# Scratch tensors of a projection pass laid out as they are stored

**Profiler page.** How to read it: one execution, slowest core, us unless ns; L and a number is a source line. 1 busy time by engine, 2 the same in 40 slices (tenths; PEclk the granted TensorE clock), 3 DMA queues, 4 the chain that set the end, 5 groups by cost and what they waited for, 6 DMA issues and landing times.

```text
span 2750.2 us, 49101 instructions; the slowest of 8 cores (2725.0 to 2750.2 us)
## 1 busy us (share of the span) xinstructions
PE 2602.0 (95%) x16288; PEld 1457.1 (53%) x16288; DVE 948.7 (34%) x2319; ACT 1699.7 (62%) x1892; POOL 87.6 (3%) x183
## 2 busy tenths in 40 slices
PE   7999898977999999999999999999979989999998
PEld 3554454433444444434434343433358868888887
DVE  4766573145543333213223030300014462233222
ACT  4444441135788888898898989899924433333222
POOL 0000000010100000000000000000000000000000
PEclk9999999989999999999999999999989999999999
DMA  8899987845433222202200000000163443011100
GB/s 229 224 239 239 242 222 175 196 73 80 69 57 50 51 49 43 48 15 42 37 9 15 9 15 10 6 5 5 69 226 100 131 138 124 32 40 42 45 16 32
DMA packets 218574, 237.06 MB, mean 86 GB/s; under 512 B 110544, under 2 KB 193616, under 8 KB 209216
## 3 DMA queue, kind: packets, MB, share of 16 engines
q1 hardware_dynamic: 189200, 169.91, 21.9%
q0 software_dynamic: 29056, 63.85, 12.4%
q10 hardware_dynamic: 80, 0.16, 0.0%
HBM read 223.22 MB, written 73.20 MB: 108 GB/s over the span
## 4 chain that ended last, share of the span: by engine, by line
PE 82%; DMA 6%; DVE 5%; SPq 3%; issue 3%; ACT 1%; DVEq 0%; POOL 0%; ACTq 0%; POOLq 0%
PE psS L1010 21%; PE psO L1029 19%; PE pG L1404 5%; PE pZ L1427 4%; PE pU L1427 4%; PE pG L1318 4%; PE psS L1012 3%; DMA xq<-xb 3%; PE pU L1404 3%; PE p_v L599 2%; PE pZ L1343 2%; PE pU L1330 2%; SPq L407 2%; PE p_vcn L570 1%; PE p_st L550 1%
## 5 line engine op out<-in xcount | busy, mean ns | idle before, releaser
L963 ACT ACTIVATE PT<-psS 128x1024 bf16<-128x1024 f32 x1216 | 1169.2, 1012 | 165.5 <-PE psS L1012 139.4
L1010 PE MATMUL psS<-QA,KT 127*128 127x512 bf16 (+1 forms) x2176 | 667.6, 378 | 2.7 <-ACT PT L963 1.6
L1029 PE MATMUL psO<-PT,VAf 128*128 128x512 bf16 x2176 | 648.5, 379 | 7.3 <-DVE OT L1151 6.4
L1151 DVE CAST OT<-psO 65x512 bf16<-65x512 f32 x128 | 87.9, 687 | 809.4 <-PE psO L1029 790.3
L1029 PEld LDWEIGHTS psO<-PT,VAf 128*128 128x128 bf16 x2176 | 211.3, 98 | 270.1 <-issue 16.5
L1010 PEld LDWEIGHTS psS<-QA,KT 127*128 127x128 bf16 (+1 forms) x2176 | 153.3, 96 | 352.7 <-issue 317.8
L498 DVE SCALAR_TENSOR_TENSOR uTw<-xq,gn,rs 128x512 bf16<-128x512 f32 x256 | 172.5, 747 | 131.7 <-ACT rs L463 123.1
L454 ACT ACTIVATE WQ<-xq 128x2048 bf16<-128x2048 f32 x64 | 121.3, 1909 | 118.7 <-DMA xq<-xb 118.6
L1593 DVE TENSOR_TENSOR GH<-yT 128x512 bf16<-128x512 bf16 x128 | 54.2, 424 | 316.4 <-ACT yT L1509 316.4
L1404 PE MATMUL pG<-u,W1m 128*128 128x256 bf16 x1376 | 158.6, 273 | 0.0
L1012 PE MATMUL psS<-uTw,ident 128*128 128x512 bf16 x384 | 148.5, 387 | 0.0
(11 more groups left out here) (221 smaller groups left out, 2882.4 us busy)
## 6 DMA issues: line engine op xcount, KB each, us to landing
xq<-xb SPq DMA_DIRECT2D x64, 1024.0 KB, 11.1
w_d<-w_m POOLq DMA_DIRECT2D x64, 256.0 KB, 4.5
xoE<-xT_own SPq DMA_DIRECT2D x8, 1024.0 KB, 6.3
W1m<-w_d POOLq DMA_DIRECT2D x2, 4096.0 KB, 22.0
ht_d<-xoE SPq DMA_DIRECT2D x8, 1024.0 KB, 5.4
KT<-w_d POOLq DMA_DIRECT2D x2, 4096.0 KB, 13.8
QA<-qn_d SPq DMA_DIRECT2D x88, 64.0 KB, 2.4
xoE<-ht_d SPq DMA_DIRECT2D x5, 1024.0 KB, 5.7
```

What stands on the lines that cost most here:

```text
L963: ACT.activation(probs(ps, pi), psS[q % 2][:, 0:ps.width(pi), :].rearrange("p a c -> p (a c)"), AF.Exp).then_inc(exp_done, 1)
L1010: mm = PE.matmul(psS[q % 2][:, h2, :], lhsT, rhs, start=True, stop=not biased)
L1029: mm = PE.matmul(psO[ps.idx % 2][:], v, pr[:, h2 * 512:(h2 + 1) * 512], start=(i == 0), stop=(i == ps.n - 1))
L1151: DVE.tensor_copy(OT[ps.idx % NOT][0:65, :], psO[ps.idx % 2][0:65, :]).then_inc(evacuated, 1)
```

**Starting point.**

| what | value |
|---|---|
| median time | 2753.74 us |
| the profiled execution: its own span on the slowest core | 2750.2 us |
| spans of the 8 cores | 2725.0 to 2750.2 us |
| busy share of TensorE, VectorE, ScalarE | 95%, 34%, 62% |
| projection pass | 0 to 449 us |
| compression stage (queries, then compression) | 449 to 568 us |
| DMA packets, whole span | 218574, of which 110544 under 512 bytes |
| DMA queue of SyncE, 0 to 620 us | 84320 packets, 105.31 MB, 61.1% of 16 engines |
| DMA queue of GpSimd, 0 to 620 us | 11984 packets, 20.58 MB, 20.5% of 16 engines |
| DMA share in slices of the first 69 us each | 8, 8, 9, 9, 8, 7, 8, 4, 5 tenths |
| a 1 MB half of an input block, issue to landing | 11.1 us (median of 64) |
| store of 128 tokens' normalized input, 256 KB | 13.2 us (median of 16) |
| longest waits of TensorE, 20 to 449 us | 19.6 us in 10 for the squares |

**Reference program.**

```python
u = rms_norm(h, norm_mix_pre[l])
(q_n, kc_n, vc_n, ks_n, vs_n, kw_n, vw_n, g_n,
 q_s, k_s, v_s, gate_a, gate_b) = jnp.split(u @ w_in[l], IN_OFFSETS, axis=-1)
kc = compress_kv(kvr(kc_n), cmp_pos_k[l], cmp_w1_k[l], cmp_w2_k[l])
vc = compress_kv(kvr(vc_n), cmp_pos_v[l], cmp_w1_v[l], cmp_w2_v[l])
o_a = nsa_attention(q_n, kc, vc, kvr(ks_n), kvr(vs_n), kvr(kw_n), kvr(vw_n), g_n, bias_nsa)
o_b = swa_sink_attention(q_s, k_s, v_s, attn_sinks[l], bias_swa)
y = jax.nn.sigmoid(gate_a) * (o_a @ w_up_nsa[l]) + jax.nn.sigmoid(gate_b) * (o_b @ w_up_swa[l])
h = h + rms_norm(y @ w_out[l], norm_mix_post[l])
u = rms_norm(h, norm_mlp_pre[l])
f = jnp.square(jax.nn.relu(u @ w_mlp_in[l])) @ w_mlp_out[l]
h = h + rms_norm(f, norm_mlp_post[l])

def compress_kv(kv, pos, w1, w2):      # blocks of 32 tokens, one every 16
    ...
    return jax.nn.gelu(flat @ w1) @ w2
```

**Modification.** kcnT, vcnT and uo_d are laid out in the order in which the buffers hold them; each partition's part of a store is one run. The normalized input uT is held as token tile, feature chunk, token instead of feature chunk, token, and every matmul that reads it takes a view. The core's own keys (window and sliding) go into one buffer and one store, and so do its own values. The indicator rows grow from 63 to 64. The compression stage reads kcnT and vcnT in the order in which it uses them, in 16 loads for each group of keys and 20 for each of values. Its readers are adapted.

```diff
-    indic = inp("indic", [63, S], BF16)
+    indic = inp("indic", [64, S], BF16)
...
-    kcnT = scratch("kcnT", [128, 16, 1024])
-    vcnT = scratch("vcnT", [128, 16, 1024])
+    kcnT = scratch("kcnT", [128, 8, 16, 128])
+    vcnT = scratch("vcnT", [128, 9, 16, 128])
...
-    uo_d = scratch("uo_d", [128, 8, 2048])
+    uo_d = scratch("uo_d", [128, 16, 8, 128])
...
-    kw_d = scratch("kw_d", [64, 16, 2, 640])
-    vw_d = scratch("vw_d", [128, 16, 5, 2, 65])
-    k2_d = scratch("k2_d", [64, 16, 2, 256])
-    v2_d = scratch("v2_d", [128, 16, 2, 2, 65])
+    ko_d = scratch("ko_d", [128, 16, 896])
+    vo_d = scratch("vo_d", [128, 16, 910])
...
-        uq = [x[:].rearrange("p k n -> p (k n)").bitcast(BF16).rearrange("p (k n) -> p k n", k=8) for x in xq]
+        uq = [x[:].rearrange("p k n -> p (k n)").bitcast(BF16).rearrange("p (j k n) -> p j k n", j=8, k=8) for x in xq]
...
-                mm = PE.matmul(p_q[:], WQ[hp // 4][:, kc, 128 * (hp % 4):128 * (hp % 4) + 128], uq[ob // 2][:, kc, 512 * (ob % 2):512 * (ob % 2) + 512],
+                mm = PE.matmul(p_q[:], WQ[hp // 4][:, kc, 128 * (hp % 4):128 * (hp % 4) + 128], uq[ob // 2][:, 4 * (ob % 2):4 * (ob % 2) + 4, kc, :],
...
-            uT = [uTw[:, 4096 * i:4096 * i + 4096].rearrange("p (k n) -> p k n", k=8) for i in range(2)]
+            uT = [uTw[:, 4096 * i:4096 * i + 4096].rearrange("p (t k n) -> p t k n", t=4, k=8) for i in range(2)]
...
-            kst = [sbA(f"kst{i}", [128, 640], BF16) for i in range(2)]
-            k2st = [sbA(f"k2st{i}", [128, 256], BF16) for i in range(2)]
-            vst = [sbA(f"vst{i}", [128, 5, 2, 65], BF16) for i in range(2)]
-            v2st = [sbA(f"v2st{i}", [128, 2, 2, 65], BF16) for i in range(2)]
+            kst = [sbA(f"kst{i}", [128, 896], BF16) for i in range(2)]
+            vst = [sbA(f"vst{i}", [128, 7, 2, 65], BF16) for i in range(2)]
...
-                    return 2 * (tb // 4) + 1, 128 * (tb // 4), tb % 4
+                    return 2 * (tb // 4) + 1, tb // 4, tb % 4
                 m = (tb + 2) // 4
-                return 2 * m, max(0, 128 * m - 64), tb - max(0, 4 * m - 2)
+                return 2 * m, m, tb - max(0, 4 * m - 2)
...
-                            use, n0, place = group(i, tb)
+                            use, m, place = group(i, tb)
                             nn = 32 * place + 32
                             SP.wait_ge(stg_done, 2 * tb + i + 1)
-                            SP.dma_start(out=(kcnT, vcnT)[i].ap()[:, :, n0:n0 + nn], in_=stg[use % 3][:, :, 0:nn]).then_inc(stg_out[use % 3], 16)
+                            SP.dma_start(out=(kcnT, vcnT)[i].ap()[:, m, :, 0:nn], in_=stg[use % 3][:, :, 0:nn]).then_inc(stg_out[use % 3], 16)
...
-                        for g in range(2):
-                            SP.dma_start(out=kw_d.ap()[:, j, g, :], in_=kst[b][64 * g:64 * g + 64, :]).then_inc(own_out[b], 16)
-                            SP.dma_start(out=k2_d.ap()[:, j, g, :], in_=k2st[b][64 * g:64 * g + 64, :]).then_inc(own_out[b], 16)
-                        SP.dma_start(out=vw_d.ap()[:, j], in_=vst[b][:]).then_inc(own_out[b], 16)
-                        SP.dma_start(out=v2_d.ap()[:, j], in_=v2st[b][:]).then_inc(own_out[b], 16)
+                        SP.dma_start(out=ko_d.ap()[:, j], in_=kst[b][:]).then_inc(own_out[b], 16)
+                        SP.dma_start(out=vo_d.ap()[:, j], in_=vst[b][:].rearrange("p t g e -> p (t g e)")).then_inc(own_out[b], 16)
...
-                        SP.dma_start(out=uo_d.ap()[:, :, j * 128:(j + 1) * 128], in_=uT[1][:, :, 384:512]).then_inc(uo_out, 16)
+                        SP.dma_start(out=uo_d.ap()[:, j], in_=uT[1][:, 3]).then_inc(uo_out, 16)
...
-                        SP.dma_start(out=KT[64:127, g, cut], in_=indic.ap()[:, cut]).then_inc(indic_in, 16)
+                        SP.dma_start(out=KT[64:128, g, cut], in_=indic.ap()[:, cut]).then_inc(indic_in, 16)
...
-                        SP.dma_start(out=uq[0], in_=uo_d.ap()[:, :, 0:1024]).then_inc(uq_in[0], 16)
+                        SP.dma_start(out=uq[0], in_=uo_d.ap()[:, 0:8]).then_inc(uq_in[0], 16)
                     if tb == 31:
                         SP.wait_ge(uo_out, 16 * 16)
-                        SP.dma_start(out=uq[1], in_=uo_d.ap()[:, :, 1024:2048]).then_inc(uq_in[1], 16)
+                        SP.dma_start(out=uq[1], in_=uo_d.ap()[:, 8:16]).then_inc(uq_in[1], 16)
...
-                        DVE.scalar_tensor_tensor(uT[s][:, kc, :], xt[s][:, kc, :], gn[:, 0, kc:kc + 1], rs[s][:],
+                        DVE.scalar_tensor_tensor(uT[s][:, :, kc, :], xt[s][:, kc, :].rearrange("p (t n) -> p t n", t=4), gn[:, 0, kc:kc + 1],
+                                                 rs[s][:].rearrange("p (t n) -> p t n", t=4),
...
-                        DVE.tensor_copy(k2st[b][:], p_kcn[:, 0:256]).then_inc(k2_copied, 1)
+                        DVE.tensor_copy(kst[b][:, 640:896], p_kcn[:, 0:256]).then_inc(k2_copied, 1)
...
-                            mm = PE.matmul(pp[:], WK[:, kc, 128 * i:128 * i + 128], u[:, kc, :], start=(kc == 0), stop=(kc == 7))
+                            mm = PE.matmul(pp[:], WK[:, kc, 128 * i:128 * i + 128], u[:, :, kc, :], start=(kc == 0), stop=(kc == 7))
...
-                    c0 = 384 if s == 0 else 0
+                    t0 = 3 if s == 0 else 0
                     for kc in range(8):
-                        mm = PE.matmul(p_w[:, 0:512 - c0], WW[:, kc, 0:128], u[:, kc, c0:512], start=(kc == 0), stop=(kc == 7))
+                        mm = PE.matmul(p_w[:, 0:512 - 128 * t0], WW[:, kc, 0:128], u[:, t0:4, kc, :], start=(kc == 0), stop=(kc == 7))
...
-                            mm = PE.matmul(pv, u[:, kc, 128 * t4:128 * t4 + 128], WV[:, kc, 0:w], start=(kc == 0), stop=(kc == 7))
+                            mm = PE.matmul(pv, u[:, t4, kc, :], WV[:, kc, 0:w], start=(kc == 0), stop=(kc == 7))
...
-                src = (kcnT, vcnT)[kv].ap()[64 * g:64 * g + 64].rearrange("p (ul b) n -> p b ul n", b=2)
+                src = (kcnT, vcnT)[kv].ap()[64 * g:64 * g + 64].rearrange("p m (ul b) n -> p m b ul n", b=2)
                 for b in range(2):
-                    POOL.dma_start(out=X2[i][64 * b:64 * b + 64], in_=src[:, b]).then_inc(x2_in[i], 16)
+                    dst = X2[i][64 * b:64 * b + 64]
+                    if kv == 0:
+                        for ul in range(8):
+                            POOL.dma_start(out=dst[:, ul].rearrange("p (m n) -> p m n", n=128), in_=src[:, :, b, ul]).then_inc(x2_in[i], 16)
+                    else:
+                        for ul in range(8):
+                            POOL.dma_start(out=dst[:, ul, 64:960].rearrange("p (m n) -> p m n", n=128), in_=src[:, 1:8, b, ul]).then_inc(x2_in[i], 16)
+                        POOL.dma_start(out=dst[:, :, 0:64], in_=src[:, 0, b, :, 0:64]).then_inc(x2_in[i], 16)
+                        POOL.dma_start(out=dst[:, :, 960:1024], in_=src[:, 8, b, :, 0:64]).then_inc(x2_in[i], 16)
...
-                    PE.wait_ge(x2_in[i], 32)
+                    PE.wait_ge(x2_in[i], (256, 320)[kv])
...
-                eng.dma_start(out=KWj[j % 2][0:64], in_=kw_d.ap()[:, j]).then_inc(win_in[j % 2], 16)
+                eng.dma_start(out=KWj[j % 2][0:64], in_=ko_d.ap()[:, j, 0:640].rearrange("(g d) n -> d g n", g=2)).then_inc(win_in[j % 2], 16)
...
-                    SP.dma_start(out=VWj[j % 2][:, 0:650], in_=vw_d.ap()[:, j].rearrange("p t g e -> p (t g e)")).then_inc(win_in[j % 2], 16)
+                    SP.dma_start(out=VWj[j % 2][:, 0:650], in_=vo_d.ap()[:, j, 0:650]).then_inc(win_in[j % 2], 16)
 
                 def swa_load(j):
                     p = j % 2
-                    SP.dma_start(out=K2j[p][0:64], in_=k2_d.ap()[:, j]).then_inc(swa_in[p], 16)
+                    SP.dma_start(out=K2j[p][0:64], in_=ko_d.ap()[:, j, 640:896].rearrange("(g d) n -> d g n", g=2)).then_inc(swa_in[p], 16)
                     SP.dma_start(out=QS[p][0:64].rearrange("p g (r q) -> p (g r) q", r=4),
                                  in_=qs_d.ap().rearrange("(r d) t -> d r t", d=64)[:, :, 128 * j:128 * j + 128]).then_inc(swa_in[p], 16)
-                    SP.dma_start(out=V2j[p][:, 0:260], in_=v2_d.ap()[:, j].rearrange("p t g e -> p (t g e)")).then_inc(swa_in[p], 16)
+                    SP.dma_start(out=V2j[p][:, 0:260], in_=vo_d.ap()[:, j, 650:910]).then_inc(swa_in[p], 16)
...
-                        SP.dma_start(out=uE0, in_=uo_d.ap()[:, :, 0:EB]).then_inc(uE0_in, 16)
+                        SP.dma_start(out=uE0, in_=uo_d.ap()[:, 0:2]).then_inc(uE0_in, 16)
...
-                    SP.dma_start(out=uE[eb % 2][:], in_=uo_d.ap()[:, :, cols(eb)]).then_inc(uE_in[eb % 2], 16)
+                    SP.dma_start(out=uE[eb % 2][:], in_=uo_d.ap()[:, 2 * eb:2 * eb + 2]).then_inc(uE_in[eb % 2], 16)
...
-                            mm = PE.matmul(pG[n % 2][:, a, :], Wg[:, kc, a, fc * 128:(fc + 1) * 128], uE[eb % 2][:, kc, :],
```

(23 more changed lines are left out.)

**After the run.** Change in run time: -0.67%.

The kernel after takes 2737.76 us in the median, against 2755.68 us for the kernel before beside it: a ratio of 0.9933, 95% interval 0.9919 to 0.9948. Its profiled execution spans 2732.9 us on its slowest core (core 7), where that of before spans 2750.2 us (core 0). In the two kernels that were run last, cores 4 to 7 showed a clock of 0.973 to 0.979 where cores 0 to 3 had 0.982 to 0.983; of these two, cores 0 to 3 are compared, with cores 0 to 3 of the kernel before.

The account below looks back on a forecast made before the run. The prediction took TensorE and the DMA engines to run neck and neck in the projection pass, with full DMA making input tiles late. It summed -28 + 16 = -12 us to 2742 us, range 2714 to 2778 us.

Parts of the forecast that it names:

- 28 us gained in the projection pass: Projection pass: 28 of about 31 us of waiting for late input tiles go once stores run in longer pieces.
- 16 us lost in the compression stage: Compression stage: its last load comes 37 us later, 15 to 24 us reach the end, taken as 16 us.
- TensorE's cadence of 23.5 us for two blocks is the floor of the pass, and about 31 us above it are waits: Projection pass: 32 blocks need 376 us, so it could end near 418 us; it ends at 449 us.
- The cause is a full set of DMA engines, at 40 ns for a packet of 256 bytes: Projection pass: input tiles come late because 49,000 store packets at 40 ns take 120 us of all 16 engines.
- 80 us of engine time that the forecast freed: Projection pass stores: 120 us of all 16 engines in 256-byte pieces, perhaps 40 us in 2 and 4 KB runs.
- The normalized input on a strided view costs VectorE and TensorE nothing: Projection pass: VectorE and TensorE do the same work on strided views, no time added.
- Reading back in 256-byte runs adds 12 us to each load, 48 us in all, of which 16 us reach the end: Compression stage: four 2 MB loads take 20 us each, not 8 us; about 11 us free and some slack absorb part.
- the price of 132 ns for a 2 KB packet: Compression stage before: 1024 packets of 2 KB at 132 ns make a 2 MB load take 8 us.
- The attention stages only shift: Attention stages: they move in time only, with no term in the sum.

Follow-up runs that it names:

- the two kernels that were run last: Kernel before with input blocks loaded from ScalarE's queue (slowest of four cores 2744.6 us), and with 64 indicator rows alone (2748.8 us); before 2748.6 us.

**Why the prediction was right, and where it missed.**

The forecast was 12 us faster, with 28 us gained in the projection pass and 16 us lost in the compression stage. Measured are 18 us in the median, -20.2 us and +5.9 us in the mean of the cores. The main cause of the result is that the projection pass lost most of its waits for input blocks, which had come late because SyncE's queue also stored scratch tensors in pieces of 256 bytes: its blocks lay 16 us behind TensorE's own cadence before and 3 us after, and with the new scratch of the compressed branch's keys and values alone they lay 1 us behind and the kernel took 0.9956 of the time before.

- **TensorE's cadence of 23.5 us for two blocks is the floor of the pass, and about 31 us above it are waits.** Right. The cadence stayed 23.5 us, and the pass now ends at 417.5 us in the mean, where the floor was put at 418 us. The gain of 28 us was taken from the slowest core, where it came (449.2 to 421.7 us from slowest to slowest); the mean over the cores was only 20.2 us, since others had stood at 430 us already. A row of the slowest core overstates what the mean core can gain, but the slowest core is what the time is taken from.
- **The cause is a full set of DMA engines, at 40 ns for a packet of 256 bytes.** Half right, and the size was off. The packet records of the kernel before give 20 ns in the mean for a 256-byte packet and 432 ns for one of 8192 bytes, so a short one costs 1.5 times as much a byte, and 32% of its time is more than its share of bytes ((20 - 432 / 32) / 20). The section "Why small descriptors are slow (HBM only)" of the Trainium skill's "DMA: Bandwidth & Descriptors" puts the fixed overhead of a 256-byte packet at 27%; the 32% here are near it, with the contention of the pass in them. Of the 80 us of engine time that the forecast freed, 32 us showed (core 0, first 400 us). And the engines stayed full: from 180 to 340 us of core 0 their share was 0.91 before and 0.94 after, while TensorE's busy time rose from 141.8 to 157.2 us. The other half is SyncE's queue, of which the forecast said nothing: issues behind a store of 2048 pieces were held up to 14.10 us with the input loads behind them. The input loads left 1.3 us after their buffer was free, in the mean, and took 9.6 us to land; after the change it is 0.1 and 8.8 us, and with the compressed branch's scratch alone 0.2 and 8.7 us. How much the late leaving is worth by itself is not shown: with the input loads moved to ScalarE's queue, all pieces unchanged, they left 1.6 us late, behind ScalarE's own waits, and landed in 8.6 us; on the four cores compared the blocks lay 9.1 us behind the cadence instead of 17.8 us, and the slowest of these cores took 4.0 us less.
- **The normalized input on a strided view costs VectorE and TensorE nothing.** Right: 745 ns and 379 ns after, 747 ns and 381 ns before.
- **The own stores were not in the sum at all.** A miss that did not show in the total: six stores made two gave 12.2 us of the pass when done alone with the 64th indicator row (0.9957), and the row by itself next to nothing. The reliefs overlap: with the compressed branch's stores alone in long runs the blocks lie only 1 us behind the cadence.
- **Reading back in 256-byte runs adds 12 us to each load, 48 us in all, of which 16 us reach the end.** This is the step that failed: it took the run of the access pattern for the packet. The four loads grew by 2.1, 1.7, 6.2 and 7.7 us, 18 us in all (keys of both groups, then values). The loads of keys are recorded as packets of 4096 bytes before and after, at 302 and 279 ns in the mean; the price of 132 ns for a 2 KB packet was the mean of a queue of 4096-byte and 512-byte ones. Where the values load, the 4096-byte packets took 316 ns before and 409 ns after (core 0, 503 to 542 and 470 to 515 us), and TensorE's one wait for such a load went from 2.9 to 9.2 us, which covers the stage's growth of 5.9 us. The Trainium skill, in the same page's section "SWDGE vs HWDGE vs iDMA", puts a packet of GpSimd's path at preferably 4096 bytes or less and up to 64 descriptors; the records of these loads agree, while others of the same queue have up to 32768 bytes (656 of them on core 0 before). With two DMAs of 2 KB runs for each load in place of 16 or 20 the stage grew by 2.7 us, so 3.2 us belong to the many issues (14.4 us on GpSimd for one load of values, 1.4 us before) and the short runs together. Of the other 2.7 us, about 2 us are the same wait, 5.0 us against 2.9 us; why it is longer is open. The table loads of the same time took longer too (759 against 664 ns for a packet of 16384 bytes).
- **The attention stages only shift.** Right within what can be seen in the mean: 2184.5 and 2185.6 us, with 6 to 10 us between the cores of one execution.

Set into the sum, the measured terms of the slowest core of each execution are -28.1 us for the pass, +4.9 us for the compression stage and +5.9 us behind it, together the -17.3 us of the spans; that the last term is more than the scatter of the cores was not shown. So the total came near the forecast in part by luck: a loss of 11 us too many in the compression stage stood against 6 us behind it that no term held. That the pass gave its 28 us is luck in part too, since the forecast gave no reason for 28 of 31 us.

**What to carry to other kernels.**

Look at the issuing queue as well as at the DMA share: an issue of many microseconds right behind a store of many short pieces holds every load behind it, and longer runs in the stores relieved it. Another queue for the loads is no sure remedy: on ScalarE's they stood behind that engine's own waits and left as late as before. Where a layout must have short runs on one side, look which queue that side is on: here stores of 256-byte runs were single packets on SyncE's queue, and loads of such runs were recorded in packets of 4096 bytes on GpSimd's. Whether the queue or the direction makes the difference was not tried. Gains of parts that feed the same wait are not added: here 31.5 us alone and 20.2 us together.

**What the runs showed of the hardware.**

- A 256-byte packet of a store took 20 ns in the mean, one of 1024 bytes 54 ns, one of 8192 bytes 432 ns (core 0 of the kernel before, by the packet records).
- An issue on SyncE's queue took 0.33 to 0.6 us when nothing was in the way, and up to 14.10 us right behind a store of 2048 pieces of 256 bytes, at a DMA share of 1.03 (196 to 216 us of core 0). With the same stores but the 1 MB loads on another queue it took 0.48 us in the median behind such a store, against 5.2 to 5.5 us.
- GpSimd took 0.7 us to issue a load of 1 MB in 2 KB runs, and 0.7 to 1.0 us to issue one of 64 to 128 KB in short runs, so that 20 issues took 14.4 us where 2 had taken 1.4 us.
- A load of 2 MB of keys took 14.5 us in two DMAs of 2 KB runs and 16.6 us in 16 of 256-byte runs, from the first issue to the last landing.
- A bf16 view of four runs of 128 elements cost VectorE's write and TensorE's moving read nothing (745 and 379 ns for 512 elements, 747 and 381 ns on the plain view).
